# One subtraction for both halves of a step's low weights in a two-layer streaming encoder

### Which function is being tuned?

```python
def _swiglu(h, w_up, w_down):
    a, b = jnp.split(h @ w_up, 2, axis=-1)
    return (jax.nn.silu(a) * b) @ w_down

def _layer(x, c, pos, l, ...):
    mod = (jax.nn.silu(c) @ w_ada[l] + b_ada[l]).reshape(B, N_SUB, 3, D_MODEL)[:, :, :, None, :]
    def pre(t, i):
        return _rms_norm(t, g_norm[l, i]) * (1.0 + mod[:, i, 1]) + mod[:, i, 0]
    x = x + 0.5 * mod[:, 0, 2] * _swiglu(pre(x, 0), w_ff_up[l, 0], w_ff_down[l, 0])
    mix, k_new, v_new, s_new = _token_mix(pre(x, 1), pos, lambda_init, w_in[l], w_out[l], ...)
    x = x + mod[:, 1, 2] * mix
    x = x + 0.5 * mod[:, 2, 2] * _swiglu(pre(x, 2), w_ff_up[l, 1], w_ff_down[l, 1])
    return x, k_new, v_new, s_new
```

### What does the change do?

In VectorE's `split`, when both halves of a step are asked for in one call, VectorE waits once, for the second high half, and makes the low parts of both with one operation over 2w columns, after which the semaphore rises by two. Calls for one half alone are as they were.

```diff
                 nn = l * (STEPS // 2) + s // 2 + j
                 w = half_cols(s)
+                if halves_of == (0, 1):
+                    dve.wait_ge(hi_ready, 4 * nn + 2 * (s % 2) + 2)
+                    dve.tensor_tensor(w_lo[s % 2][:, 0:2 * w], raw[s % 2][:, 0:2 * w], w_hi[s % 2][:, 0:2 * w], ALU.subtract)\
+                        .then_inc(lo_ready, 2)
+                    return
                 for hf in halves_of:
                     dve.wait_ge(hi_ready, 4 * nn + 2 * (s % 2) + hf + 1)
                     cols = slice(hf * w, (hf + 1) * w)
```

### What did one profiled run look like?

One profiled execution on the slowest core, in us unless ns is written; L12 is line 12 of the kernel. 1 busy time (PEld: TensorE's weight loads), 2 busy tenths in 40 slices (PEclk: granted clock), 3 DMA queues, 4 the chain that ended last, 5 costly groups with the idle time before them and its releaser, 6 DMA issues.

```text
span 1331.6 us, 22585 instructions
## 1 busy us (share of the span) xinstructions
PE 1309.2 (98%) x9031; PEld 1209.0 (91%) x9031; DVE 1024.9 (77%) x1670; ACT 571.4 (43%) x976; POOL 102.1 (8%) x85
## 2 busy tenths in 40 slices
PE   6999999999999999999999999999999999999998
PEld 3999999977678999999999999998677799999998
DVE  3499988957676998989969998985776788956532
ACT  5334344334545543434344343432454554434431
POOL 1000000202102200000110000011130130000000
PEclk9999999999999999999999999999999999999999
DMA  9987689736323676779757776985442347655751
GB/s 336 299 266 223 210 236 282 261 112 210 137 95 103 191 231 202 230 218 283 227 155 219 222 221 201 290 261 185 164 166 97 110 131 226 204 144 142 191 157 40
DMA packets 323319, 262.23 MB, mean 197 GB/s; under 512 B 8320, under 2 KB 288464, under 8 KB 322960
## 3 DMA queue, kind: packets, MB, share of 16 engines
q1 hardware_dynamic: 322128, 257.65, 63.3%
q0 software_dynamic: 1088, 3.15, 0.6%
HBM read 256.31 MB, written 4.46 MB: 196 GB/s over the span
## 4 chain that ended last, share of the span: by engine, by line
PE 94%; DVE 2%; SPq 1%; DMA 1%; POOL 1%; DVEq 0%; issue 0%; ACT 0%; ACTq 0%
PE ps L658 24%; PE ps L660 24%; PE ps L659 24%; PE ps L893 4%; PE ps L856 3%; PE ps L898 3%; PE ps L894 3%; PE ps L696 1%; PE ps L823 1%; PE ps L919 1%; PE ps L680 1%; PE ps L774 1%; PE ps L775 1%; PE ps L779 1%; DMA first_raw<-in_w_ada 1%; SPq L547 1%
## 5 line engine op out<-in xcount | busy, mean ns | idle before, releaser
L1475 DVE TENSOR_TENSOR w_lo<-raw,w_hi 128x1024 fp32r<-128x1024 f32 (+1 forms) x304 | 387.0, 1314 | 46.3 <-ACT w_hi L1168 44.9
L658 PE MATMUL ps<-h_hi,w_hi 128*128 128x322 f32 x1344 | 418.7, 312 | 0.0
L660 PE MATMUL ps<-h_hi,w_lo 128*128 128x322 f32 x1344 | 417.1, 310 | 0.0
L659 PE MATMUL ps<-h_lo,w_hi 128*128 128x322 f32 x1344 | 416.3, 310 | 0.0
L1168 ACT ACTIVATE w_hi<-raw 128x1024 fp32r<-128x1024 f32 (+1 forms) x304 | 324.5, 1115 | 201.5 <-PE ps L660 180.9
L658 PEld LDWEIGHTS ps<-h_hi,w_hi 128*128 128x128 f32 x1344 | 253.4, 189 | 3.9 <-issue 3.5
L659 PEld LDWEIGHTS ps<-h_lo,w_hi 128*128 128x128 f32 x1344 | 254.3, 189 | 0.0
L660 PEld LDWEIGHTS ps<-h_hi,w_lo 128*128 128x128 f32 x1344 | 252.5, 188 | 0.0
L1232 ACT ACTIVATE t_buf<-t_buf,shift_w 128x256 f32<-128x256 f32 (+1 forms) x176 | 65.9, 422 | 358.5 <-DVE t_buf L1566 358.5
L658 PE MATMUL ps<-g_hi,w_hi 128*128 128x320 f32 x704 | 218.2, 310 | 0.0
L659 PE MATMUL ps<-g_lo,w_hi 128*128 128x320 f32 x704 | 217.2, 309 | 0.0
(11 more groups left out here) (206 smaller groups left out, 1525.4 us busy)
## 6 DMA issues: line engine op xcount, KB each, us to landing
raw<-in_w_ff_up SPq DMA_DIRECT2D x176, 512.0 KB, 5.2
ada_raw<-in_w_ada SPq DMA_DIRECT2D x134, 512.0 KB, 6.4
raw<-in_w_ff_down SPq DMA_DIRECT2D x64, 704.0 KB, 6.6
raw<-in_w_in SPq DMA_DIRECT2D x48, 512.0 KB, 4.2
raw<-in_w_out SPq DMA_DIRECT2D x16, 512.0 KB, 4.1
first_raw<-in_w_ada SPq DMA_DIRECT2D x10, 512.0 KB, 9.6
tab<-in_tables SPq DMA_DIRECT2D x2, 1160.0 KB, 7.6
arena<-in_cache_k SPq DMA_DIRECT2D x2, 1024.0 KB, 6.9
```

Source lines behind the costliest of these rows:

```text
L658: pe.matmul(out, hi, mhi, start=start, stop=False)
L659: pe.matmul(out, hi, mlo, start=False, stop=False)
L660: return pe.matmul(out, lo, mhi, start=False, stop=stop)
L1475: dve.tensor_tensor(w_lo[s % 2][:, cols], raw[s % 2][:, cols], w_hi[s % 2][:, cols], ALU.subtract)\
```

### What were the times without the change?

| | |
|---|---|
| time, median of 3 runs | 1334.17 us (1333.74 to 1335.75) |
| the profiled execution's own time | 1333.39 us |
| its span in the profile | 1331.6 us |
| granted TensorE clock | 1.0 of full speed |
| TensorE matmul busy | 1309.2 us (98%) |
| VectorE busy | 1024.9 us (77%), 1670 instructions |
| ScalarE busy | 571.4 us (43%) |
| GpSimd busy | 102.1 us (8%) |
| chain that ended last, by engine | TensorE 94%, VectorE 2%, sync queue 1%, DMA 1%, GpSimd 1% |

### Did it help?

Run time went up by 1.0%.

The changed kernel took 1347.81 us (median of 6 runs, 1346.8 to 1351.01) beside 1334.79 us of the kernel before in the same runs: ratio 1.0102, 95% interval 1.0090 to 1.0113. It is 13 us slower. The profiled execution took 1347.31 us, with a span of 1345.5 us.

What follows compares the result with a forecast made beforehand. The prediction took TensorE, busy for 98% of the span, to set the end. A 1.4 us stall in the output projection less 0.2 us saved gave 1.2 us more: 1335.4 us, range 1333.4 to 1337.6 us.

Steps and rivals of the forecast that it cites:

- What bounds the kernel: Whole kernel: TensorE, busy for 98% of the span, sets the end; VectorE, at 77%, holds 2% of the chain.
- What is saved: VectorE's 148 merged pairs: about 0.1 us saved each, 15 us of VectorE, nearly all behind TensorE.
- the pair ahead of the output projection: Once a layer, this pair lies on the chain; merging it saves 0.2 us in all.
- the up steps were called covered: Up step: the pair ends at 134.78, TensorE finishes the step before at about 137.0, 2 us later.
- the output projection's third step: First low half ready at 431.57 instead of about 430.5; TensorE stalls about 0.7 us a layer, 1.4 us in both.
- The input projection's steps: The input projection's steps that the prediction read keep 2 us or more, so no loss there.
- The other side: Slower by over 0.2%, chance 0.16: later low halves at unread steps or later weight loads; five places would give 1340 us.
- later low halves at feed-forward starts: Steps not read, as in feed-forward starts: later low halves reach TensorE; part of five places at 1 us each.
- later weight loads: Other named way to a slower time, place not given; counted in the five places at 1 us each.

### Why was the prediction wrong?

The prediction was 1335.4 us, no difference beyond 0.2%; the change made the kernel 13 us slower, 1347.81 beside 1334.79 us. The main cause: one operation for both halves lets VectorE start the low part (`w_lo`) only when ScalarE has made the second high half (`w_hi`), and hands TensorE the first low half only when both are done. VectorE's idle time ahead of this operation grew from 44.9 to 130.9 us, and at a few places in each layer there was no room for that. With the wait for the second high half alone (two operations, each with its own release) the kernel took 1341.14 us beside 1335.99, 5.2 us more; the rest of the loss needs the one long operation with its late release.

- **What bounds the kernel.** The prediction held that TensorE, 98% busy, sets the end and that VectorE, at 77%, is nearly off the chain. That was right for the kernel before, and too coarse for the change: in the second layer's first up steps, which also sum conditioning weights, VectorE was busy for 6.95 of the 7.08 us of a step. The average hid a second engine at its limit.
- **What is saved.** About 0.1 us a pair was forecast, 15 us of VectorE, nearly all behind TensorE. The mechanism was right and the size near: an operation of 2.29 us instead of a pair of 2.35, and 12 us of busy time less. None of it showed in the time, and neither did the 0.2 us forecast for the pair ahead of the output projection: TensorE was 2.8 us later than before on both sides of it.
- **The step that failed: the up steps were called covered.** The prediction compared when the low part is ready, up to 1 us late for the second high half, with TensorE's next step, 2 us later. In the first feed-forward, where it read a step, this held: TensorE lost nothing in those up steps, and the wait was 0.39 us. But the comparison was of one low part in one step. It left out that everything VectorE does behind the low part is late as well, and that lateness adds up where VectorE has no slack. At the turn from up to down steps VectorE waited 1.03 and 0.67 us for the high halves of the first two down steps; the last block of gated activations, which it makes behind them, came late, and in three of the four feed-forwards TensorE stood still for it: 1.75 to 1.8 us a turn, about 0.35 us of it a wait for the first down step's low part. In the second layer's first up steps VectorE and ScalarE form a loop (evacuate, activate, two high halves, low part, sum, next evacuation) that took 7.49 us against 7.08 before, until the low part itself was late. With the wait alone, where the first half is released early, the loop took 7.49 us too, and TensorE lost 0.25 us there instead of 2.03. With two operations put back in just the first two down steps of each feed-forward the loss fell from 13.0 to 7.8 us; with the second sum moved ahead of the low part, so that the high half is there in time, 5.5 us of the losses at the turns and in those up steps were gone.
- **The mis-sized term: the output projection's third step.** A stall of 0.7 us a layer was forecast, at the right place. It measured 1.29 us at the step's first matmul. The forecast started the operation where VectorE is free and charged no wait there; the second high half made it 0.43 us later, it took 0.04 us more than estimated, and 0.14 us went by between its end and the first matmul.
- **The input projection's steps were called safe by 2 us.** That margin was of the weights. At its fifth step TensorE also waits for PSUM banks that VectorE frees at the end of a chain of normalizing and rotating projected tiles. That chain got longer twice: by an earlier low part for which VectorE waited 2.09 us instead of 0.99, and by GpSimd's power, which the chain needs and which took 3.0 us instead of 1.9 beside the longer operation. The loss is 0.8 us a layer; two operations in the step beside the power took it to 0.01 us in both layers together.
- **The other side was named, but priced too low.** The prediction gave later low halves at feed-forward starts as the strongest way to a slower time, with five places at 1 us each. Three such places were there: the third up step of both second feed-forwards (0.85 us each) and of the second layer's first (0.7 us). It also named later weight loads, which the traces don't show. The largest losses came by the lateness of VectorE's other work, which it didn't name.

The sum of the places is 13.75 us by the start times of the same TensorE instructions in the two traces: 5.7 at the turns from up to down steps, 2.0 in the second layer's first up steps, 1.6 in the input projection, 2.7 in the output projection, 1.7 in the second feed-forward's third up step. With two operations put back at these places alone, and one operation at most of the 148 pairs, the kernel took 1336.25 us beside 1334.84. Of the 1.4 us that are left by the times, the trace shows 0.8 us, a wait for the low part one step earlier than the third up step; the rest is not settled.

### What carries over to other kernels?

Before two operations are merged, ask what each of them waited for and who waited for each: the merged one starts with the latest input and releases with the last output. Look for the engine's fullest step, not its mean share, and follow what stands behind the operation in the engine's order, since the stall may show there. A saving on an engine that isn't the bottleneck bought nothing here (12 us of VectorE's time), but a delay on it costs as soon as its slack in one step is spent.

### What did the runs show of the hardware?

A GpSimd operation that started while VectorE ran a subtraction with two SBUF inputs ended only after that subtraction, however long it was. GpSimd's power of 128x4 values took 1.01 us with no such operation beside it, 1.91 us beside the first of two subtractions of 1024 columns and 3.01 us beside one of 2048 columns; in both it ended 0.86 us after that subtraction. The second of the two subtractions did not hold it: the power ended while that one ran. The additions of 128x320 values took 0.87 us at the start of the program, with VectorE idle, and ended 0.73 us after the subtraction beside which they started, as here in the trace after:

```profile
18.61 0.87 POOL L2008 TENSOR_TENSOR std<-t_buf,std 128x320 f32<-128x320 f32 x1 [0.16 <-issue]
...
226.12 3.09 DVE L1474 TENSOR_TENSOR w_lo<-raw,w_hi 128x2816 fp32r<-128x2816 f32 x1 [0.57 <-ACT w_hi L1168]
226.52 3.42 POOL L2008 TENSOR_TENSOR std<-t_buf 128x320 f32<-128x320 f32 x1 [206.02 <-ACT t_buf L1240]
```

Most of these additions went from a mean of 1.53 to 2.05 us, and GpSimd's busy time from 102.1 to 123.5 us, though its work was the same and VectorE was busy for 7 us less. The Trainium skill says in GPSIMD Engine Reference, Key points, that GpSimd shares its SBUF interfaces with VectorE and contends with VectorE instructions that have two SBUF inputs. The traces agree, and here the length of the single operation, not VectorE's busy time, set what GpSimd lost.
